# Hybrid attention block on 8 cores: keys projected between the small projections, other raw buffers for two token chunks, and some low parts and copies in another place

## The diff under test

- Loads: U0 goes first, then the first half of XT0 (its own semaphore `first_in`), `w_pre`, the second half of XT0, KD, XT1, XT2, XT3, and then the tables. KD stands third in `CHUNKS`. XT1 gets a raw buffer of its own (`raw_u`) in the place of `u0_t`, `u0_s`, which are written later; XT2 takes the one that XT3 had; the others move on by one.
- PE: `late_keys(j)` projects blocks 7 to 4 for features 2j and 2j+1 (24 matmuls). They run after small projections 0, 2 and 3, and the fourth part before the mean is waited for. `dsa_keys(3)` to `dsa_keys(0)` each go later in the program than before, beside the indexer's steps; PE waits for the first four gate blocks ahead of `dsa_keys(3)`.
- ACT: the high part of KD comes after the squares of XT0; blocks 7 to 4 are copied out in one go; `v_hi` goes ahead of the first exponential.
- DVE: the low part of KD after that of XT0, the sums of squares one chunk later each, the low part of IQ ahead of `mean_sq`, that of KG ahead of `ik_lo`, and `q_lo` ahead of the scan.
- POOL: WO2's low part goes behind the silu product; `v_lo` and `attn_m` go ahead of the last step of that product.

```diff
-            for n in CHUNKS[:4]:
+            sp.dma_start(raw_of("XT0")[:, S:2 * S], t_in["XT0"][:, S:2 * S]).then_inc(q[f"raw_in{RAW_SLOT['XT0']}"], 16)
+            for n in ("KD", "XT1", "XT2", "XT3"):
                 load(n)
...
-            for j in range(4):
-                m = small_projection(j)
-            m.then_inc(q["u0_ready"], 1)
+            def late_keys(j):
+                if j == 0:
+                    pe.wait_ge(*low_done("KD"))
+                w_hi, w_lo = by_k("KD", KT)
+                for p in range(OWN, 3, -1):
+                    bank, side = KD_PLACE[p]
+                    cols = slice(p * P, (p + 1) * P)
+                    for k in (2 * j, 2 * j + 1):
+                        m = three(...)
+                    if j == 3:
+                        m.then_inc(q["kd_ready"], 1)
+            small_projection(0)
+            late_keys(0)
+            small_projection(1)
+            small_projection(2)
+            late_keys(1)
+            small_projection(3).then_inc(q["u0_ready"], 1)
+            late_keys(2)
             pe.wait_ge(q["tab_in"], 16)
...
-            dsa_keys(7)
             pe.wait_ge(q["gate_w_split"], 1)
             pe.wait_ge(q["u0_lo"], 2)
             gate_pair(0)
             gate_pair(1)
+            late_keys(3)
             pe.wait_ge(q["mean_ready"], 1)
             gate_pair(2)
-            dsa_keys(6)
             full_projection("IQ", 3, q["iq_ready"])
-            dsa_keys(5)
-            dsa_keys(4)
+            pe.wait_ge(q["z_ready"], 4)
+            dsa_keys(3)
             pe.wait_ge(q["iq_nat"], 1)
             gate_pair(3)
+            dsa_keys(2)
...
-            dsa_keys(2)
+            pe.wait_ge(q["iq_t_lo"], 1)
+            dsa_keys(1)
...
             indexer_logits(0)
-            dsa_keys(1)
+            dsa_keys(0)
             indexer_logits(1)
-            dsa_keys(0)
```

```diff
 (POOL)
-            for n in ("WO0", "WO1", "WO2"):
-                low(n)
+            low("WO0")
+            low("WO1")
             pool.wait_ge(q["silu_log"], 1)
...
-            pool.wait_ge(q["silu_exp"], 1)
-            pool.tensor_tensor(r_val[:], r_val[:], r_neg[:], ALU.mult).then_inc(q["silu_done"], 1)
             pool.wait_ge(q["v_hi_done"], 1)
             pool.wait_ge(q["masked"], 4)
             pool.tensor_tensor(v_lo[:], ...).then_inc(q["v_lo_done"], 1)
...
+            pool.wait_ge(q["silu_exp"], 1)
+            pool.tensor_tensor(r_val[:], r_val[:], r_neg[:], ALU.mult).then_inc(q["silu_done"], 1)
+            low("WO2")
             pool.wait_ge(q["o_sq"], 1)
```

More of the change, by code:

```diff
@@ L62 @@
 T_COLS = T_GATE_LO + 1
-CHUNKS = ["U0", "XT0", "XT1", "XT2", "XT3", "KD", "IQ", "KG", "XN0", "DQ0", "XN1", "DQ1", "GQ", "XN2", "XN3",
+CHUNKS = ["U0", "XT0", "KD", "XT1", "XT2", "XT3", "IQ", "KG", "XN0", "DQ0", "XN1", "DQ1", "GQ", "XN2", "XN3",
           "WO0", "WO1", "WO2", "WO3"]
@@ L93 @@
     LOW_ON[_n] = "V"
[L95 to L98, removed]
+RAW_X, RAW_GATE, RAW_OWN, RAW_AT, RAW_U = 6, 7, 8, 9, 10
+FF_RAW_SLOTS = (2, 0, 4, 3, 1, 5)
+RAW_SLOT = {"XT1": RAW_U, "XT2": RAW_X, "XN3": RAW_GATE}
+for _i, _n in enumerate(n for n in CHUNKS[:FF_FIRST] if n not in ("XT1", "XT2", "XN3")):
     RAW_SLOT[_n] = _i % RAW_SLOTS
 for _i, _n in enumerate(CHUNKS[FF_FIRST:]):
-    RAW_SLOT[_n] = (3, 2, RAW_OWN, RAW_AT)[_i] if _i < 4 else FF_RAW_SLOTS[(_i - 4) % 6]
+    RAW_SLOT[_n] = (3, 1, RAW_OWN, RAW_AT)[_i] if _i < 4 else FF_RAW_SLOTS[(_i - 4) % 6]
 RAW_BEFORE, RAW_COUNT, _last = {}, {}, {}
@@ L171, in block_program @@
             [("relu_h", [P, 2, HALF]), ("x1", [P, D])])
-        (u0_t, u0_s, ik_lo, ik_hi, junk, ties, run, _, key_lo, r_log, r_neg, sq_junk) = region(
+        (raw_u, u0_t, u0_s, ik_lo, ik_hi, junk, ties, run, _, key_lo, r_log, r_neg, sq_junk) = region(
             "u0_hold", 2 * S,
+            [("raw_u", [P, CHUNK_ELEMS])],
             [("u0_t", [P, S]), ("u0_s", [P, S], F32R)],
@@ L322, in _ @@
             load("KG")
-            free("XT3")
+            free("XT2")
             sp.dma_start(cap[:], t_in["cap"]).then_inc(q["cap_in"], 16)
@@ L405, in _, with small_projection @@
             u_hi, u_lo = by_k("U0", KT)
-            def small_projection(j):
-                pe.wait_ge(q["w_hi"], INDEX[f"XT{j}"] + 1)
+            def small_projection(j, between=None):
                 for part in range(2):
                     if part:
+                        if between is not None:
+                            between()
                         pe.wait_ge(*low_done(f"XT{j}"))
                     for k in (2 * j, 2 * j + 1):
+                        if k == 0:
+                            pe.wait_ge(q["first_hi"], 1)
+                        elif not part:
+                            pe.wait_ge(q["w_hi"], INDEX[f"XT{j}"] + 1)
                         for hh in range(2):
@@ L959, in _ @@
             act.activation(r_log[:], r_log[:], ACT.Ln, bias=1.0).then_inc(q["silu_log"], 1)
+            act.wait_ge(q["key_roped"], 2)
+            act.copy(v_hi[:], kv_n[:, :, P:256]).then_inc(q["v_hi_done"], 1)
             def softmax_exp(h):
@@ L1246, in scaled_low, with add_squares @@
                                                 op1=ALU.subtract)
[L1248 to L1257, removed]
+            def add_squares(j):
                 dve.wait_ge(q["squared_act"], 2 * j + 2)
@@ L1264, in _ @@
                     link(m)
-            m.then_inc(q["squared"], 1)
+                return m
+            low("U0")
+            for j in range(4):
+                n = f"XT{j}"
+                for i in range(2):
+                    dve.wait_ge(*((q["first_hi"], 1) if j == 0 and i == 0 else (q["w_hi"], INDEX[n] + 1)))
+                    k = 2 * j + i
+                    m = scaled_low(xt_lo[:, k, :], raw_of(n)[:, i * S:(i + 1) * S], w_pre[:, k:k + 1], xt_hi[:, k, :])
+                m.then_inc(q["low_v"], 1)
+                if j == 0:
+                    low("KD")
+                else:
+                    add_squares(j - 1)
+            add_squares(3).then_inc(q["squared"], 1)
             dve.wait_ge(q["tab_in"], 16)
@@ L1351, in _ @@
             log_gates(0)
-            low("KG")
             for j in range(2 * IDX_HEADS):
```

35 lines of the change are left out of this document (18 added, 17 removed).

## The program it belongs to

```python
h = rmsnorm(x, norm_mix_pre)
proj = h @ w_in                      # GLA q,k,v,gate,r | sparse q,k,v | indexer q,k,w
gla_out = gla_mixer(...)             # chunked gated linear attention, 4 heads
# sparse mixer, per block of 128 queries
score = sum_h w_h * relu(qi_h . ki)  # indexer, then top 256 keys per query
p = softmax(q . k_sel * D**-0.5);  dsa_out = p @ v_sel
mixed = concat([gla_out, dsa_out]) @ w_out
x = x + rmsnorm(mixed, norm_mix_post)
x = x + rmsnorm(relu(rmsnorm(x, norm_ffn_pre) @ w_ff1)**2 @ w_ff2, norm_ffn_post)
```

## Where the time went without the edit

| | us |
|---|---|
| median of 3 runs | 295.29 (295.0 to 295.77) |
| the profiled execution | 294.99 |
| its span, slowest core (core 4) | 293.1 |

### Profiler output for the unedited kernel

How to read it: one execution, slowest core, us unless ns; L and a number is a source line. 1 busy time by engine, 2 the same in 40 slices (tenths; PEclk the granted TensorE clock), 3 DMA queues, 4 the chain that set the end, 5 groups by cost and what they waited for, 6 DMA issues and landing times.

```text
span 293.1 us, 3770 instructions; the slowest of 8 cores (289.1 to 293.1 us)
## 1 busy us (share of the span) xinstructions
PE 263.6 (90%) x1452; PEld 224.3 (77%) x1452; DVE 227.7 (78%) x299; ACT 176.8 (60%) x220; POOL 107.4 (37%) x79
## 2 busy tenths in 40 slices
PE   0396799999999989999999599999999999999991
PEld 0274699999899979976478487888888888888870
DVE  0499769568999999999779664995799797887742
ACT  3698504667754624115676836784988878768810
POOL 0000054342978999699999610025000000000001
PEclk9999569999999999999999979999999999999998
DMA  6996991003065324769748683484599999999201
GB/s 143 316 339 106 330 343 66 2 0 146 0 236 195 144 86 177 234 242 309 247 157 296 228 252 145 170 261 184 169 348 314 324 321 351 344 341 345 114 0 73
DMA packets 10218, 61.54 MB, mean 210 GB/s; under 512 B 1636, under 2 KB 2008, under 8 KB 3416
## 3 DMA queue, kind: packets, MB, share of 16 engines
q1 hardware_dynamic: 10200, 61.30, 63.0%
HBM read 60.77 MB, written 0.52 MB: 209 GB/s over the span
## 4 chain that ended last, share of the span: by engine, by line
PE 52%; DVE 32%; ACT 7%; DMA 3%; issue 2%; POOL 2%; DVEq 0%; SPq 0%; POOLq 0%; ACTq 0%
PE ps L369 14%; DVE junk L1376 14%; PE ps L371 14%; PE ps L370 14%; DMA raw<-in_XT 3%; DVE xt_lo L1245 3%; PE ps L391 2%; DVE key L1384 2%; DVE reject L1377 2%; DVE prob L1418 2%; ACT xt_hi L805 1%; DVE scores L1364 1%; PE ps L466 1%; PE ps L742 1%; ACT prob L963 1%
## 5 line engine op out<-in xcount | busy, mean ns | idle before, releaser
L802 ACT CAST ring_hi<-raw 128x2048 fp32r<-128x2048 f32 (+1 forms) x32 | 59.5, 1881 | 11.5 <-DMA raw<-in_U 4.3
L1241 DVE TENSOR_TENSOR ring_lo<-raw,ring_hi 128x2048 fp32r<-128x2048 f32 (+1 forms) x23 | 51.1, 2238 | 15.4 <-ACT ring_hi L802 15.2
L369 PE MATMUL ps<-ring_hi,xt_hi 128*128 128x256 f32 (+1 forms) x152 | 45.5, 299 | 1.4 <-POOL ring_lo L1096 1.4
L370 PE MATMUL ps<-ring_lo,xt_hi 128*128 128x256 f32 (+1 forms) x152 | 44.9, 295 | 0.0
L371 PE MATMUL ps<-ring_hi,xt_lo 128*128 128x256 f32 (+1 forms) x152 | 44.8, 295 | 0.0
L1096 POOL TENSOR_TENSOR ring_lo<-raw,ring_hi 128x2048 fp32r<-128x2048 f32 x9 | 42.7, 4762 | 0.5 <-ACT ring_hi L802 0.5
L1217 POOL TENSOR_SCALAR stat<-stat 128x1 f32<-128x1 f32 x3 | 2.4, 806 | 109.0 <-ACT sq_junk L1079 85.9
L1376 DVE TENSOR_SCALAR_CACHE_REDUCE junk<-scores,key 128x1024 bf16<-128x1024 f32 x32 | 40.9, 1279 | 1.1
L1241 DVE TENSOR_TENSOR more_lo<-raw,more_hi 128x2048 fp32r<-128x2048 f32 x12 | 27.2, 2291 | 6.7 <-ACT more_hi L802 6.7
L369 PEld LDWEIGHTS ps<-ring_hi,xt_hi 128*128 128x128 f32 x152 | 30.2, 198 | 2.0 <-POOL ring_lo L1096 1.6
L370 PEld LDWEIGHTS ps<-ring_lo,xt_hi 128*128 128x128 f32 x152 | 30.2, 198 | 0.5
(11 more groups left out here) (272 smaller groups left out, 665.9 us busy)
## 6 DMA issues: line engine op xcount, KB each, us to landing
raw<-in_WO SPq DMA_DIRECT2D x4, 1024.0 KB, 6.4
raw<-in_XT SPq DMA_DIRECT2D x3, 1024.0 KB, 8.3
raw<-in_XN SPq DMA_DIRECT2D x3, 1024.0 KB, 5.8
raw<-in_DQ SPq DMA_DIRECT2D x2, 1024.0 KB, 6.8
w_gr<-in_GR SPq DMA_DIRECT2D x2, 1024.0 KB, 8.6
w_gv<-in_GV SPq DMA_DIRECT2D x2, 1024.0 KB, 8.5
raw<-in_F_0a SPq DMA_DIRECT2D x2, 1024.0 KB, 11.3
raw<-in_F_0b SPq DMA_DIRECT2D x2, 1024.0 KB, 6.9
```

The source lines that it names most:

```text
L369: pe.matmul(out_ap, a_hi, b_hi, start=first, stop=False, skip_group_check=shared)
L370: pe.matmul(out_ap, a_hi, b_lo, start=False, stop=False, skip_group_check=shared)
L802: act.copy(split_of(n)[0], raw_of(n)).then_inc(q["w_hi"], 1)
L1241: dve.tensor_tensor(lo, raw_of(n), hi.bitcast(F32), ALU.subtract).then_inc(q["low_v"], 1)
```

## Timing with the edit

The edit saved 1.0% of the run time.

| | before | after |
|---|---|---|
| median of the runs | 295.29 us | 292.3 us |
| the profiled execution | 294.99 us | 292.26 us |
| span, slowest core | 293.1 us | 290.4 us |

The ratio is 0.990, with a 95% interval of 0.988 to 0.992.

A forecast was written before the change was run, and what follows sets the result against it. Chains of waits bound the kernel up to 193 us, then dense PE with full DMA. From 294.99, 0.2 (front) and 1.8 (behind the search) leave 293.0; the median lies 0.3 above, so 293.2 us, range 290.3 to 295.9.

The forecast's parts named there:

- (a) to (e): Ahead of the search: key work put before the token chunks delays them, the mean to 39.4 from 37.6, its root 1.8 us.
- Step 1: After the search: `q_lo` moves from 139.19 to 134.7, so PE goes straight on, 0.85 us gained at GV0.
- step 3: First head after the search: exponential 0.7 later at 153.5, but with WO2 moved its normalisation ends at 155.3 instead of 158.3.
- Steps 4 and 5: Heads after the search: fourth masked at 158.35 against 161.0; `v_lo` and last normalisations done at 163.6, between 161.0 and 164.9.
- Steps 6 and 7: GLA output at 165.1 instead of 167.69; then WO2's low part holds up WO3's and `o_rstd`: 1.2 to 2.5 gained, 1.8 taken.
- The last stage: End of the kernel: F2_0's load goes from 163.4 to 169.5, yet it and WO2's and WO3's low parts are covered.
- Without blocking: Rival after the search: POOL and DVE do not block each other, 4.2 us gained instead of 1.8, time 290.8; chance 0.2.
- The clock did not stay full: Rival in the front: the clock stays full, 2.5 + 1.8 us gained, time 290.9; chance 0.13.
- The slower one: Rival in the front: half clock lasts 13.8 us behind PE's new wait, search 2.7 later, time 296.2; chance 0.12.

## Review

### Why the prediction was right, and where it was not

**The sum** (0.2 in the front, 1.8 behind the search) came out as 0.2 and 2.7. Sign and place are right; the term behind the search was half as large again, and the 0.2 is partly luck, as two errors of 2 us cancel in it and the same front gave up to 1.2 in other executions. Of the steps under the sum some failed.

- *The front, (a) to (e).* KD's low part ended at 18.52 and not 17.6, and the first 24 key matmuls took 5.2 us and not 3.9 (0.21 us each, the pace of the lower clock, though the windows give 1.00 there). So small projection 3 ended at 35.0 and not 32.5, the copies of `u0` near 37.2 and not at 35.2, so IQ's low part ended at 41.35, 2 us later than forecast, and the IQ projection on PE at 47.06 instead of 44.6. The root took 1.66 us and not 3.69, so the gates ended at 49.74, against 49.6 forecast: two errors of 2 us that cancel. PE's 5 us of idle time were 2.74 for the same lateness of PE. The clock, taken as half for 5 us, was so for about 3.5. That cost 1.4 us, as the unused matmuls show, where the forecast had 2.3 (2.5 less 0.2) for its 5: the price of a microsecond was about right, the number of them not.
- *Step 1, `q_lo`.* Here the step failed. The 0.85 us at GV0 are right, but step 3 took the 5.21 us of the first normalisation for something that only WO2's move ends. In fact an earlier start by half a microsecond is enough, since the border between two POOL operations lay under 0.1 us behind the start of that normalisation. `q_lo` alone gives 2.9 us of time. The step had called such borders a race and looked at core 2 for it, and then did not ask what its own 0.65 us do to the race.
- *Step 3, the tails of 216.3 and 219.* The difference was read off the right cores and given to the wrong cause alone: 1.0 us is the normalisation and 1.9 the clock behind PE's wait. The forecast named the granted clock only ahead of the search.
- *Steps 4 and 5.* The fourth head was masked at 157.9 (forecast 158.35). Of the last three normalisations one stood behind `v_lo` (2.66 us) and one came off with 0.94, so they ended at 162.55, against 163.6 taken and bounds of 161.0 and 164.9. That is the mis-sized term, 1 us.
- *Steps 6 and 7.* GLA output at 164.03 without a wait for `attn_m` (165.1 forecast); WO2's low part at 163.64 and WO3's over 3 us, as forecast; `o_gla` at 171.57, just outside 171.8 to 173.1, and the gain of 2.7 just outside 1.2 to 2.5. The mechanism, POOL's low part holding up DVE's and that holding up `o_rstd`, is shown by its removal: 1.3 us for WO2's part, 2.4 with WO3's.
- *The locked port.* WO3's low part, an operation of 2.29 us, took 3.61 and 5.75 beside WO2's on POOL and ended 2.15 us after it both times; the normalisation, with a single input tensor, took 5.21 beside it and 0.75 alone. The Trainium skill ("SBUF — State Buffer", section "Who interferes with whom") has a rule for each: a VectorE operation with two SBUF inputs and a GpSimd operation that reads SBUF contend, and `tensor_scalar` is among the operations that can take the shared pair, when their operands allow it. The trace agrees with both.
- *The last stage* was covered, as forecast: the tail falls with every edit down to 212.6 us.
- *The rivals.* Without blocking would have been 4.2 us in the tail; the kernels with the low parts last and `v_lo` late reach 5.0 and 6.4 below the 219.0 of before, so the blocking was real and cost more than forecast. The clock did not stay full behind the new wait (0.58 to 0.82 over 48 to 54 us on the eight cores). The slower one needed half clock for over 11 us; it lasted 3.5.

### What to carry to other kernels

Where an operation's duration stands far above that of its kind, ask which operation on the engine that shares its port began or ended at that moment, and how far the border is: an edit of half a microsecond anywhere ahead can move it across, and be worth several times itself (0.65 us forecast, 2.9 measured). When an edit's size is read from one execution, first see how far kernels with the same program in that stretch differ, and measure from the last instruction that the edit cannot touch: here that took a gain of 1.5 us down to 0.8 and one of 2.2 to 1.4. Price a wait of TensorE with the clock behind it, read from windows of two microseconds in every stretch and not only where the clock was looked for first. An operation that has no hurry (a low part needed over 10 us later) belongs behind the last one that somebody waits for, on both engines that share the port.

### What the hardware showed that was not expected

- The same wait of PE, 2.30 us at the same point of the program, was followed by half clock on one core (0.83 over ten us, 1.9 us lost) and by full clock on another. Across cores of one execution the clock is thus part of the scatter, not of the program alone. The 2.7 us wait in the front did the same: half clock behind it on most cores, full clock on a few.
- A root over 128x8 elements on POOL took 3.69 us beside a low part on DVE and 1.66 us without: the small operation pays for the large one on the other engine.
- Matmuls whose result nobody reads, 24 of them in a gap of TensorE, brought the search 1.4 us forward by holding the clock at 2.4 GHz.
- Whether a normalisation on DVE took 0.75 or 5.21 us hung on hundredths of a microsecond between its start and that of a large POOL operation (0.08 us ahead of it or 0.06).
